# A two-layer transformer trunk: output projection and second norm by halves of the tokens

**Trace summary.** One profiled execution on the slowest core, in us unless ns is written; L12 is line 12 of the kernel. 1 busy time (PEld: TensorE's weight loads), 2 busy tenths in 40 slices (PEclk: granted clock), 3 DMA queues, 4 the chain that ended last, 5 costly groups with the idle time before them and its releaser, 6 DMA issues.

```text
span 3316.8 us, 49012 instructions
## 1 busy us (share of the span) xinstructions
PE 3130.9 (94%) x19954; PEld 2830.8 (85%) x19954; DVE 2140.4 (65%) x3443; ACT 1203.1 (36%) x1985; POOL 653.9 (20%) x450
## 2 busy tenths in 40 slices
PE   5999999999789999999989998999997999999998
PEld 4998766668689999999979986666696999999998
DVE  5894745555878878878766847455416544454986
ACT  3222445553342232233342324455525323223332
POOL 0001232212012222231010103222220222231400
PEclk7997989999889999999999979999998999999999
DMA  6210000005424444476221100000220222224752
GB/s 270 93 39 6 13 5 5 3 21 198 140 79 139 124 131 137 123 272 200 63 112 42 31 1 14 5 3 3 83 74 34 73 80 80 62 78 144 247 167 78
DMA packets 109153, 287.96 MB, mean 87 GB/s; under 512 B 10560, under 2 KB 14080, under 8 KB 104576
## 3 DMA queue, kind: packets, MB, share of 16 engines
q1 hardware_dynamic: 108928, 284.82, 26.0%
HBM read 234.81 MB, written 49.98 MB: 86 GB/s over the span
## 4 chain that ended last, share of the span: by engine, by line
PE 72%; DVE 14%; ACT 5%; issue 4%; DMA 3%; SPq 1%; POOL 1%; DVEq 0%; ACTq 0%; POOLq 0%
PE ps L1493 29%; PE ps L1015 12%; PE ps L1406 7%; PE ps L1522 4%; DVE dots_o L2604 2%; PE ps L1371 2%; PE ps L1240 2%; PE ps L1393 2%; PE ps L1392 2%; PE ps L1394 2%; DVE wr L2768 2%; DVE gd L2770 1%; PE ps L1182 1%; DVE pmx L2494 1%; PE ps L1142 1%
## 5 line engine op out<-in xcount | busy, mean ns | idle before, releaser
L1493 PE MATMUL ps<-t_low,wr 128*128 128x288 f32 x4224 | 581.3, 299 | 21.6 <-ACT diag L1960 10.6
L1493 PEld LDWEIGHTS ps<-t_low,wr 128*128 128x128 f32 x4224 | 575.6, 192 | 22.8 <-issue 17.6
L1522 PE MATMUL ps<-gd,wr 128*128 128x288 f32 x3696 | 503.4, 299 | 22.4 <-DVE z L2814 21.6
L1522 PEld LDWEIGHTS ps<-gd,wr 128*128 128x128 f32 x3696 | 501.0, 191 | 24.6 <-issue 13.5
L1493 PE MATMUL ps<-t_up,wr 128*128 128x288 f32 x3168 | 440.4, 300 | 19.2 <-DVE t_up L2632 10.8
L1493 PEld LDWEIGHTS ps<-t_up,wr 128*128 128x128 f32 x3168 | 433.1, 192 | 24.0 <-issue 15.8
L1015 PE MATMUL ps<-a_hi,w_halves 128*128 128x384 f32 x1992 | 411.7, 337 | 13.7 <-DVE a_lo L2149 5.0
L1015 PEld LDWEIGHTS ps<-a_hi,w_halves 128*128 128x128 f32 x1992 | 349.3, 188 | 24.1 <-issue 7.5
L2494 DVE TENSOR_REDUCE pmx<-ps 128x1 f32<-128x384 f32 (+1 forms) x400 | 213.5, 542 | 175.4 <-PE ps L1371 171.6
L1406 PE MATMUL ps<-pt,va 128*128 128x512 f32 (+1 forms) x608 | 302.1, 579 | 0.0
L1823 ACT ACTIVATE pt<-ps 128x512 f32<-128x512 f32 (+1 forms) x304 | 175.7, 579 | 254.3 <-PE ps L1394 252.0
(11 more groups left out here) (336 smaller groups left out, 4744.9 us busy)
## 6 DMA issues: line engine op xcount, KB each, us to landing
acts<-z SPq DMA_DIRECT2D x44, 576.0 KB, 7.2
f_raw<-wgu SPq DMA_DIRECT2D x24, 1024.0 KB, 6.2
wada_f<-wada_c SPq DMA_DIRECT2D x96, 256.0 KB, 2.7
f_raw<-wdn SPq DMA_DIRECT2D x88, 256.0 KB, 3.1
z<-wgu SPq DMA_DIRECT2D x20, 1024.0 KB, 6.5
gd_raw<-acts SPq DMA_DIRECT2D x66, 288.0 KB, 3.5
w_raw<-win SPq DMA_DIRECT2D x32, 512.0 KB, 3.6
wada_o<-wada_b SPq DMA_DIRECT2D x24, 512.0 KB, 4.4
```

Of the source, the lines that this page charges most:

```text
L1493: mm = MM(ps[:, bank + j, 0:QC], wr[:, w_slot(f, i), w, ks], t[:, a, k, j * QC:(j + 1) * QC], start=(first and k == 0 and n == 0), stop=(k ...
L1522: mm = MM(ps[:, D_BANK[2 * o + e], 0:QC], wr[:, d_slot(st), w, os_], gd[:, st % DR, a, e * QC:(e + 1) * QC], start=(fresh and f == 0 and v ...
```

**Timings so far.**

| what | layer 0 | layer 1 |
|---|---|---|
| median of 3 runs | 3319.34 us (3317.3 to 3323.08) | |
| profiled execution, its span | 3318.58 us, 3316.8 us | |
| mean granted TensorE clock | 0.956 | |
| output projection's matmuls | 771.0 to 878.9 us | 2410.0 to 2516.1 us |
| TensorE at full rate in gate-and-up from | 943.6 us | 2573.9 us |
| last gate-and-up matmul starts | | 3049.0 us |
| granted clock under the projection | 1.00 (771 to 879) | 1.00 (2411 to 2509) |
| granted clock behind it | 0.55 (879 to 898), 0.74 (898 to 940) | 0.83 (2509 to 2530), 0.75 (2530 to 2570) |
| VectorE busy, 771 to 879 | 91.03 of 108 us | |
| VectorE busy, 940 to 1391 | 357.86 of 451 us | |

**Task.**

```python
sh1, sc1, g1, sh2, sc2, g2 = jnp.split(jax.nn.silu(cond) @ p['w_ada'] + p['b_ada'], 6, axis=-1)
mix = jnp.concatenate([y_m, y_c, y_a.reshape(B, T, MLA_W)], axis=-1) @ p['w_out']
x = x + g1 * mix
h2 = rmsnorm(x, p['norm2_g']) * (1 + sc2) + sh2
gu = h2 @ p['ffn_w_gu']                    # 1024 -> 2 * 2816
x = x + g2 * ((jax.nn.silu(gu[..., :D_FF]) * gu[..., D_FF:]) @ p['ffn_w_down'])
```

**Modification.** The projection becomes sixteen half chunks: eight output chunks over the left 576 tokens, then the same eight over the right 576, with matmuls of 288 columns; the weights of each chunk are loaded and split twice. Residual, squares, sums of squares and statistics go by half. The left half's scaling, shift and Y11 and Y21 with their remainders run beside the right half's projection, and Y11, Y21, Y12 and Y22 are stored as halves of `a_hi` and `a_lo`. The first two steps of gate-and-up are one list, `FIRST_TWO`: (0, 1), (0, 2) and (1, 1), which read only Y11 and Y21, come first. The right half's last sums of squares stand behind the first product, the spreading of its inverse root behind the second. GpSimd scales Y22, ScalarE applies gain and shift to it. All operand sums t1 to t4 and the remainders are on VectorE, in an order where Y22's remainders come after t4. Eight modulation chunks of layer 0 (features of g2) move to its gate-and-up, which then does 56 instead of 48, six instead of five places a step.

```diff
-LATE = 48 - 16 - EARLY
+LATE = 40 - 16 - EARLY
...
+        FIRST_TWO = ((0, 1), (0, 2), (1, 1), (0, 5), (0, 6), (0, 7), (0, 3), (0, 4), (1, 6), (1, 5), (1, 2), (1, 7), (1, 3), (1, 4))
...
-                for n in range(16, 24):
+                for n in range(16, 32):
                     if n >= 18:
                         sp.wait_ge(w_hi_ok.sem, w_hi_ok.at(l, n - 1))
                         sp.wait_ge(w_lo_ok.sem, w_lo_ok.at(l, n - 1))
...
-                        cut = (0, 4, 8, 12, 16, 20, LATE)
+                    if l == 0 and 18 <= n < 25:
+                        cut = (0, 4, 6, 8, 10, 12, 14, LATE)
                         for m in range(cut[n - 18], cut[n - 17]):
                             if m >= 4:
                                 sp.wait_ge(adao_used.sem, m - 3)
...
+                    if n == 25:
+                        if l == 0:
+                            sp.wait_ge(adao_used.sem, LATE)
+                        sp.dma_start(p22[:, :], wgu[l, 0, :, 1, KH * P:2 * KH * P]).then_inc(raw_in[0].sem, 16)
...
+                def half_chunk(n):
+                    h, buf = (n - 16) // 8, n % 2
+                    pe.wait_ge(w_lo_ok.sem, w_lo_ok.at(l, n + 1))
+                    if n >= 18:
+                        pe.wait_ge(z_free_d.sem, z_free_d.at(l, n - 15))
+                    for k in range(KC):
...
+                        for w, a, first, last in ((whi, a_hi, True, False), (whi, a_lo, False, False), (wlo, a_hi, False, True)):
+                            for b in range(2):
+                                at0 = h * HALF + b * QC
+                                mm = MM(ps[:, 2 * buf + b, 0:QC], w, a[:, k, at0:at0 + QC],
...
-                for n in range(16, 24):
-                    chunk3(n)
+                for n in range(16, 32):
+                    half_chunk(n)
                     if n > 16:
-                        sums(1, n - 17)
-                sums(1, KC - 1)
...
-                rows(1)
+                        half_sums(n - 17)
+                    if n == 26:
+                        half_rows(0)
...
-                for f in range(FC):
-                    for i in order_of(f):
+                for f, i in FIRST_TWO:
+                    gate_up(f, i)
+                    if (f, i) == (0, 1):
+                        half_sums(15)
+                    if (f, i) == (0, 2):
+                        half_rows(1)
...
+                    if n == 26:
+                        for f, i in FIRST_TWO[3:7]:
+                            weight_high(f, i)
+                        half_rows(0)
+                    if n in (27, 28):
+                        for k in range(KH):
+                            shifted(("Y11", "Y21")[n - 27], k, True)
                 copy_a(0)
+                half_root(1)
+                half_rows(1)
...
+                for m in range(16):
+                    residual(m)
+                    if l == 0 and m < 8:
+                        this_modulation(2 * m)
+                        this_modulation(2 * m + 1)
...
+                    if m == 8:
+                        half_statistics(0)
+                    if m == 10:
+                        weight_sums(0, 0)
+                        weight_sums(0, 1)
+                        for f, i in FIRST_TWO[0:3]:
+                            weight_low(f, i)
+                    if m == 11:
+                        for f, i in FIRST_TWO[3:7]:
+                            weight_low(f, i)
...
+                        for k in range(4):
+                            scaled(0, 0, k)
+                    if m == 12:
+                        for k in range(4):
+                            scaled(1, 0, k)
+                    if m in (13, 14):
+                        for k in range(4):
+                            low_y(("Y11", "Y21")[m - 13], k)
+                half_statistics(1)
...
                 for k in range(4):
                     t1(k)
-                    scaled(1, 1, k)
...
+                for k in range(KH):
+                    G.tensor_tensor(right(4 + k), right(4 + k), inv_rows[:, HALF:TOK], ALU.mult).then_inc(t_p.sem, 1)
```

More of the change, by code:

```diff
@@ L322, in build, with t_part @@
         s9.close()
+        s9 = ExitStack()
+        sb("s9_at2", [P, 2 * KC * P + 9216], F32, s9)
+        p22 = sb("p22", [P, KH * P], F32, s9)
+        s9.close()
         wada_o = [wada_o4[:, j] for j in range(4)]
[L324 to L328, removed]
+        norm_sq, nt0 = z2[:, 0:2, :], z2[:, 2:4, :]
+        def t_part(name, a, k):
+            if name in ("T2", "T3", "T4"):
+                return t_up[:, ("T2", "T3", "T4").index(name), a, k, :]
+            c = k + (4 if name in ("Y21", "Y22") else 0)
+            h = 0 if name in ("Y11", "Y21") else 1
+            return (a_hi, a_lo)[a][:, c, h * HALF:(h + 1) * HALF]
         def left(c):
@@ L346, in raw_piece, with first_piece @@
             return z[:, 2 * m + h, 0:KH * P] if f and f % 2 == 0 else f_raw[:, m, at0:at0 + KH * P]
+        def first_piece(f, i):
+            if (f, i) == (1, 1):
+                return p11[:, :]
+            if (f, i) == (0, 4):
+                return p22[:, :]
+            return {1: raw_piece(f, 0, 0), 2: raw_piece(f, 0, 1), 4: raw_piece(f, 1, 1)}.get(i)
         def sums_of(f, j):
@@ L418, in raw_count @@
         def raw_count(f):
-            return f // 2 if f and f % 2 == 0 else (f + 1) // 2 + 1
+            return f // 2 if f and f % 2 == 0 else (f + 1) // 2 + 3
         def raw_side(f):
@@ L519, in build @@
         crow_o_ok = sig("crow_o_ok", 0)
[L520 to L528, removed]
+        sq_ok = sig("sq_ok", 3 * KC)
+        sq_used = sig("sq_used", 3 * KC)
+        spilled_r = sig("spilled_r", 16 * KC)
+        rs_var = sig("rs_var", 3)
+        rs_root = sig("rs_root", 3)
+        rs_inv = sig("rs_inv", 3)
+        rs_row = sig("rs_row", 3)
+        rs_rows = sig("rs_rows", NB + 4)
         nh_ok = sig("nh_ok", KC + 2)
@@ L532, in build @@
         spilled = sig("spilled", 32 + 16 * KC)
[L533 to L536, removed]
+        w_in_ = [sig(f"w_in{i}", 16 * 16) for i in range(2)]
+        w_hi_ok = sig("w_hi_ok", 32)
+        w_lo_ok = sig("w_lo_ok", 32)
+        w_used = sig("w_used", 32)
         z_free_a = sig("z_free_a", 11)
@@ L713, in bank_of @@
             if i in (5, 3):
-                return 6 if f == 0 and i == 3 else Z_BANK
+                return Z_BANK
             return Y_BANK
@@ L852, in _ @@
                         sp.dma_start(x[:, :, :], spill).then_inc(x_back.sem, 16)
-                    if n == 20:
+                    if n >= 19:
+                        spill_half(n - 19)
+                    if n == 22:
                         load_raw(0)
[L855 to L862, removed]
+                        sp.dma_start(p11[:, :], wgu[l, 1, :, 0, 0:KH * P]).then_inc(raw_in[0].sem, 16)
+                    if n == 25:
+                        if l == 0:
+                            sp.wait_ge(adao_used.sem, LATE)
+                        sp.dma_start(p22[:, :], wgu[l, 0, :, 1, KH * P:2 * KH * P]).then_inc(raw_in[0].sem, 16)
+                    if n == 30:
+                        sp.wait_ge(f_wlo.sem, f_wlo.at(l, 7))
+                        load_raw(1)
+                for m in (13, 14, 15):
+                    spill_half(m)
                 if l + 1 < DEPTH:
@@ L892, in _ @@
                         load_raw(f + 2)
-                    for place in range(5):
+                    for place in range(6):
                         if l + 1 < DEPTH:
@@ L982, in _, with sums, rows @@
             for l in range(DEPTH):
[L984 to L988, removed]
+                def sums(c):
+                    pe.wait_ge(sq_ok.sem, sq_ok.at(l, c + 1))
                     for b in range(NB):
[L990 to L994, removed]
+                        mm = MM(ps[32 * b:32 * b + 32, 0, 0:BLK], ones[:, 0:32], norm_sq[:, c % 2, b * BLK:(b + 1) * BLK],
                                 start=(c == 0), stop=(c == KC - 1))
                     mm.then_inc(sq_used.sem, 1)
-                def rows(which):
-                    pe.wait_ge(rs_inv.sem, rs_inv.at(l, which + 1))
+                def rows():
+                    pe.wait_ge(rs_inv.sem, rs_inv.at(l, 1))
                     for b in range(NB):
@@ L1003, in rows, with half_sums, half_rows @@
                     mm.then_inc(rs_row.sem, 1)
+                def half_sums(m):
+                    h, c = m // 8, m % 8
+                    pe.wait_ge(sq_ok.sem, sq_ok.at(l, KC + m + 1))
+                    for b in range(2):
+                        mm = MM(ps[32 * b:32 * b + 32, 6 + h, 0:QC], ones[:, 0:32], n2sq[:, m % 2, b * QC:(b + 1) * QC],
+                                start=(c == 0), stop=(c == KC - 1))
+                    mm.then_inc(sq_used.sem, 1)
+                def half_rows(h):
+                    pe.wait_ge(rs_inv.sem, rs_inv.at(l, 2 + h))
+                    for b in range(2):
```

(143 more changed lines are left out.)

260 lines of the change are left out of this document (98 added, 162 removed).

**Outcome.** Run time went up by 1.8%.

The changed kernel takes 3381.29 us (median of three runs, 3377.86 to 3381.48) against 3319.34 us: ratio 1.0182, 95% interval 1.0159 to 1.0205. It is 62 us slower, where 21 us less was forecast.

What follows compares the result with a forecast made beforehand. TensorE was taken as the limit in projection and gate-and-up, idling in between. Layer 1 saves 20 us, layer 0 gains 5, modulations moved into gate-and-up cost 4: 3319 minus 21 gives 3298 us, between 3278 and 3316; faster 0.78.

Steps and rivals of the forecast that it cites:

- VectorE time that is mostly free there; I take off 4 us: Layer 0's gate-and-up: modulations moved there cost VectorE time that is mostly free, 4 us off the gain.
- The way to a slower time that was named: Layer 0's held weight loads lower TensorE's clock, extra modulations stall each gate-and-up step a microsecond: 3330 us; slower 0.11.
- The gain behind the projection: Between projection and full-rate gate-and-up: 25 us saved in layer 1, some 28 in layer 0 with its longer tail.
- the forecast 41: Layer 1: TensorE at full rate about 41 us behind the projection, eight products done by then, 15 us lost.
- The steps that the forecast named: Behind the projection: 8.5 us to the inverse rows, then VectorE's scaling, operand sums and remainders in fours at 2.7 us.
- the count in fours: VectorE behind the projection: scaling, T1 to T4, Y22 and remainders, each four operations at 2.7 us, ending with T4's remainder.
- The halves' price in the projection: In the projection: ScalarE's shifts delay weight roundings, costing 5 us.
- 23 us late through the modulations: Layer 0's projection ends about 23 us late, because a later chunk's weight load waits for the last modulation.
- about 70 us from 787: Layer 0's projection: 16 modulations, 8 residuals and 8 remainder delays take about 70 us; half the projection lasts 52 from 771.

**Why the prediction was wrong.**

**The main cause.** Somewhat over half of the loss of 62 us is the modulation of g2, moved from the projection into layer 0's gate-and-up, where each step now has six instead of five modulation items on VectorE. With those items left out and all else kept, the kernel took 3347.8 us instead of 3381.3, and TensorE's waits for VectorE's evictions in that stage fell from 31.2 to 0.5 us. The rest is smaller pieces: without the other modulation dots, under layer 0's shortened projection, the kernel took 3372.1 us, and with Y22's scaling back from GpSimd on VectorE 3374.2. With all three undone it took 3326.1, so that the halves by themselves cost about 4: they make the projections longer by about as much as the stages behind them become shorter.

**The step that failed first: "VectorE time that is mostly free there; I take off 4 us".** It cost 33 us. The busy share of VectorE before, 358 in 451 us, was read as free time for the rest. An item costs about 1.6 us of VectorE (two dots of 0.75 us and their read-out, up to 1.9 us a dot where GpSimd runs beside them), and 112 items at six a step fill 18.7 steps: the 31.2 us of waits are 1.67 us a step, about one item. VectorE's idle time was no reserve, because it lies in waits inside its own queue, for ScalarE's rounding of weights whose slot TensorE has just freed, and for the items' own loads: 66.2 us in 400 before, and still 59.2 with the sixth item. That moving the item one eviction on does not help is shown by setting it behind the eviction it had delayed: the wait moved to the next eviction (29.7 us instead of 31.2), and the time hardly changed (3376.2). Put where VectorE had been idle, the item met its own load: 3443.8 us. No run gave the loads another buffer, so whether waits for them could have been turned into room is open. The way to a slower time that was named had two parts. The extra modulations were to stall each gate-and-up step by a microsecond; this came, with 1.67 us. Held weight loads were to let the clock fall in layer 0's projection; a little of this came too, with a granted clock of 0.94 there instead of 1.00.

**The gain behind the projection was put at 25 and 28 us; it was 6.6 us in layer 1 and some 15 in layer 0** (539.4 us before, less the 524.0 of the kernel without g2's items). The left half did move under the projection, and three products ran early, eight in all by the time of full rate, as forecast. But full rate came 57 us behind layer 1's projection, not the forecast 41. The steps that the forecast named come to 35.5 us (8.5 to the inverse rows and ten fours of 2.7), so 5.5 of its 41 had no step of their own. The trace has some 21 us more than the named steps. First, scaling was taken at 0.7 us each: with GpSimd's multiplies beside them the four took 7.72 us, and 3.01 with Y22's scaling back on VectorE, which brought 7 us in all. The Trainium skill (SBUF — State Buffer, "Who interferes with whom") says that a VectorE instruction with two SBUF inputs contends with a GpSimd instruction that reads SBUF; the pair of 7.72 and 3.01 us agrees with it. Second, the count in fours ended with T4's remainder. The trace has it end at 2635.1, and then weight sums, weight remainders and evictions before TensorE is released at 2641.7: 6.6 us that the forecast had not counted. Third, ahead of T4's remainder VectorE stands from 2626.9 to 2631.1 with a weight remainder, a wait of 2.9 us for TensorE and an eviction: 4.2 us, also not counted. Fourth, T1's remainder took 5.8 us instead of 2.7, because T1's roundings stood between Y22's shifts on ScalarE (waits of 1.33 us). The other 2.6 us are an eviction ahead of Y22's remainder, a slower remainder of T4 (4.0 us, beside a GpSimd addition) and the inverse rows. Only the first of these was tested by a run; the others are read from the trace.

**The halves' price in the projection was put at 5 us; in layer 1 it was 16.7.** The trace accounts for some 15. The last attention output is awaited before the first chunk's end: before, a chunk of 12.7 us hid it, a half chunk of 6.5 doesn't (3.6 us). Fifteen sums of squares of 0.61 us and a spreading of 0.68 stand where six of 0.78 stood (5.1 us; the seventh came behind). Sixteen half chunks of 6.53 us are 2.8 us more than eight chunks of 12.71. And ScalarE's shifts hold the last weight rounding: 25.0 us from 2552.75 to 2577.76 for work of 21.4 (3.6 us). Only the last had been foreseen, at 5 us.

**Layer 0's projection was forecast 23 us late through the modulations; it was 29.9 us longer.** The mechanism was right: the chain of waits goes from the last dot, which ended at 855 us (forecast: about 70 us from 787), to the load of a later chunk's weights to TensorE. But the dots' part was smaller, 11.5 us: without them the projection took 126.3 instead of 137.8 us. The rest, 18.4 us, is nearly the halves' price of layer 1. That the sum lies within 7 us of the forecast 23 is luck.

**Taken together:** without g2's items, without the dots and with Y22's scaling on VectorE the kernel took 3326.1 us, 4 us more than before. The halves shorten the two stages behind the projection by 31 us and lengthen the two projections by 35. That is why the change, in this order of work, did not win even with VectorE relieved. The 4.1 us by which layer 0's projection starts later, and the 3.6 us less in the down projection and the front of layer 1, lie outside the change. For the first the granted clock differs, 0.82 instead of 0.88 from 200 to 300 us; what set it, and what the second is, is not known.

**What to carry to other kernels.**

A busy share below one is not spare time of an in-order engine: before work is added to a tight loop, look between which waits of that engine it would stand, and whether the engine's next release to the critical engine comes later for it. When a stage is cut into smaller pieces to overlap its end with the next, add up what a piece had been hiding (a late operand, a weight load, a reduction per piece) before counting the overlap. And an operation given to GpSimd to spare VectorE has to be priced with VectorE running beside it.

**What was not expected of the hardware.**

GpSimd and VectorE, each with two operands in on-chip memory, slowed each other: VectorE's 128x576 scaling went from 0.75 to 1.93 us each, and GpSimd's multiplies took 1.77 us each beside it, where the median of its other multiplies of that size is 1.44. Four and four took 7.7 us, little less than one after the other (8.8), and VectorE alone does all eight in about 6. A modulation dot of 0.75 us in gate-and-up took 1.8 to 1.9 beside a GpSimd instruction.

Behind idle stretches a product of 24 matmuls took 4.96 and 5.99 us in layer 1, against 3.2 at full rate, with a granted clock of 0.78 between 2585 and 2642 us. So not all of the time behind the projection that TensorE is busy is worth its full-rate time.

```profile
2616.42 4.96 PE L1543 MATMUL ps<-t_up,wr 128*128 128x288 f32 x24 [5.06 <-DVE t_up L2674]
2624.40 5.99 PE L1543 MATMUL ps<-t_up,wr 128*128 128x288 f32 x24 [3.02 <-issue]
```
